# Two input blocks split among the plain tiles and copied in the second pair; GpSimd makes three lows of the second pair in one run

## The edit

Inputs 0 and 1 of the pairs get places of their own (`first_t1`, `first_t3_hi`, `first_t3_lo`), where their highs and lows are made during the plain tiles; the first two pairs read them there. ScalarE copies them into `xb` in the second pair's window (`move_t1` after its `keep`, `move_t3` between the third pair's splits 1 and 2), and TensorE waits for the copies in the third pair. For the second pair, ScalarE splits term 6 after terms 0 and 1, and GpSimd makes the lows of 0, 1 and 6 without a wait between them. VectorE's work in the plain tiles is put in another order, with the eight `norm_inputs` spread over the first two tiles.

```diff
+        _, first_t1 = overlay(("ahead_of_first_t1", [P, (KF + 17) * T], F32), ("first_t1", [P, 2, KH, TH], F32R))
+        _, first_t3_hi = overlay(("ahead_of_first_t3", [P, (KF - 2) * T], F32), ("first_t3_hi", [P, KH, TH], F32R))
+        _, first_t3_lo = overlay(("ahead_of_first_t3_lo", [P, (KF + 7) * T], F32), ("first_t3_lo", [P, KH, TH], F32R))
...
-        HIGH_ORDER = ((4, 6, 0, 1, 5, 2, 3), (0, 1, 2, 3, 4, 5, 6))
+        HIGH_ORDER = ((4, 6, 0, 1, 5, 2, 3), (0, 1, 6, 2, 3, 4, 5), (0, 1, 2, 3, 4, 5, 6))
...
+        def xb_part(c_, part, n):
+
+            if c_ == 0 and n < 2:
+                return first_t1[:, part]
+            if c_ == 1 and n < 2:
+                return (first_t3_hi, first_t3_lo)[part][:, :, :]
+            return xb[:, c_, part]
...
                     for n, j in POOL_LOWS:
-                        if j == 6 and n + 1 < NPAIR:
+                        if j == 6 and 1 < n < NPAIR - 1:
                             wait_sum(pool, l, f, n + 1, 1)
-                        elif j == 6:
+                        elif (n, j) == (2, 0):
+                            wait_sum(pool, l, f, 2, 1)
+                        elif j == 6 and n > 1:
                             wait(pool, h_ready, l, f * KF + TILE0 + n - 1)
...
+                    if n == 2 and c_ == 0:
+                        pe.wait_ge(t1_moved.sem, t1_moved.at(l, f))
+                    if n == 2 and c_ == 1:
+                        pe.wait_ge(t3_moved.sem, t3_moved.at(l, 2 * f + 1))
...
-                    if c_ != 6:
+                    if c_ in (2, 3):
                         act.wait_ge(split_used[SPLIT_SLOTS - 1], 2 * plain_end(l, f) + 1)
...
+            def move_t1(l, f):
+
+                act.wait_ge(xb_ready.sem, xb_ready.at(l, f * NTERM + 3))
+                act.activation(xb[:, 0], first_t1[:, :, :, :], ACT.Copy).then_inc(t1_moved.sem, 1)
+
+            def move_t3(l, f):
+
+                act.wait_ge(xb_ready.sem, xb_ready.at(l, f * NTERM + 4))
+                for part in range(2):
+                    act.activation(xb[:, 1, part], xb_part(1, part, 0), ACT.Copy).then_inc(t3_moved.sem, 1)
...
                 if n:
-                    term_split(l, f, n, 6)
+                    if n > 1:
+                        term_split(l, f, n, 6)
                     pair_high(l, f, n - 1)
                     keep(l, f, n)
+                    if n == 1:
+                        move_t1(l, f)
                 else:
-                    xb_split(l, f, 0)
                     term_split(l, f, 0, 3)
                     keep(l, f, n)
-                    xb_split(l, f, 1)
                     plain_tile(l, f, TILE0 - 1)
                     xb_split(l, f, 2)
                     plain_high(l, f, TILE0 - 1)
                     xb_split(l, f, 3)
                 if more:
-                    for j in range(6):
+                    for j in HIGH_ORDER[1] if n == 0 else range(6):
+                        if n == 1 and j == 2:
+                            move_t3(l, f)
                         term_split(l, f, n + 1, j)
...
                     plain_scale(l, f, TILE0 - 1)
-                    xb_low(l, f, 3)
                     term_low(l, f, 0, 3)
-                    xb_low(l, f, 4)
+                    xb_low(l, f, 5)
                     plain_product(l, f, TILE0 - 1)
-                    xb_low(l, f, 5)
                     term_sum(l, f, 1, 1)
                     xb_low(l, f, 6)
                     plain_low(l, f, TILE0 - 1)
...
+                plain_scale(l, f, 2)
+                plain_product(l, f, 2)
+                xb_low(l, f, 0)
+                plain_low(l, f, 2)
+                xb_low(l, f, 1)
+                input_sum(l, f, 1)
+                input_sum(l, f, 2)
+                plain_scale(l, f, 3)
+                xb_low(l, f, 2)
+                plain_product(l, f, 3)
+                input_sum(l, f, 3)
+                plain_low(l, f, 3)
+                xb_low(l, f, 3)
+                input_sum(l, f, 4)
+                plain_scale(l, f, 4)
+                xb_low(l, f, 4)
+                plain_product(l, f, 4)
+                plain_low(l, f, 4)
```

More of the change, by code:

```diff
@@ L338, in trunk_kernel @@
         outer_ready, inner_ready = sig("outer_ready", 2 * (3 * NPAIR - 1)), sig("inner_ready", 2 * (4 * NPAIR + 1))
+        t1_moved, t3_moved = sig("t1_moved", 2), sig("t3_moved", 2 * 2)
         kept_ready, c_ready = sig("kept_ready", 2 * NPAIR), sig("c_ready", 2 * NPAIR * len(C_ORDER))
@@ L407, in wait_pair @@
             eng.wait_ge(pair_loaded[u], 16 * ((2 * l + f) * (NPAIR // 2) + n // 2 + 1))
-        HIGH_ORDER = ((4, 6, 0, 1, 5, 2, 3), (0, 1, 2, 3, 4, 5, 6))
+        HIGH_ORDER = ((4, 6, 0, 1, 5, 2, 3), (0, 1, 6, 2, 3, 4, 5), (0, 1, 2, 3, 4, 5, 6))
         DVE_LOWS = ((0, 4), (0, 6), (0, 5), (0, 2), (0, 3)) + tuple((n, j) for n in range(1, NPAIR) for j in (2, 3, 4, 5))
-        POOL_LOWS = ((0, 0), (0, 1), (1, 0), (1, 1)) + tuple(
-            (m, j) for n in range(1, NPAIR) for m, j in ((n, 6), (n + 1, 0), (n + 1, 1)) if m < NPAIR)
+        POOL_LOWS = ((0, 0), (0, 1), (1, 0), (1, 1), (1, 6), (2, 0), (2, 1)) + tuple(
+            (m, j) for n in range(2, NPAIR) for m, j in ((n, 6), (n + 1, 0), (n + 1, 1)) if m < NPAIR)
         SUM_ORDER = ((3, 1, 2, 4), (1, 2, 4, 3), (3, 1, 2, 4))
@@ L421, in wait_high @@
         def wait_high(eng, l, f, n, j):
-            wait(eng, term_high, l, (f * NPAIR + n) * NTERM + HIGH_ORDER[n > 0].index(j))
+            wait(eng, term_high, l, (f * NPAIR + n) * NTERM + HIGH_ORDER[min(n, 2)].index(j))
         def wait_done(eng, l, f, n, j):
@@ L771, in pair_terms @@
                         for m, (w, part) in enumerate(((term_hi, 0), (term_hi, 1), (term_lo, 0))):
-                            mm = pe.matmul(ps[:, j, 0:TH], w[j][:, k, :], xb[:, c_, part, k, :],
+                            mm = pe.matmul(ps[:, j, 0:TH], w[j][:, k, :], xb_part(c_, part, n)[:, k, :],
                                            start=(k == 0 and m == 0), stop=(k == KH - 1 and m == 2))
@@ L1390, in xb_split @@
                         wait(act, t_ready, l, f * 4 + {6: 2, 0: 1, 1: 3, 3: 4}[c_] - 1)
-                    if c_ != 6:
+                    if c_ in (2, 3):
                         act.wait_ge(split_used[SPLIT_SLOTS - 1], 2 * plain_end(l, f) + 1)
-                act.activation(xb[:, c_, 0], xb_source(c_), ACT.Copy).then_inc(xb_high.sem, 1)
+                act.activation(xb_part(c_, 0, 0), xb_source(c_), ACT.Copy).then_inc(xb_high.sem, 1)
+            def move_t1(l, f):
[5 more added lines that the diff above has]
+                    act.activation(xb[:, 1, part], xb_part(1, part, 0), ACT.Copy).then_inc(t3_moved.sem, 1)
             def keep(l, f, n):
@@ L1447, in up @@
                     plain_tile(l, f, t)
+                    if t == 2:
+                        xb_split(l, f, 4)
                     plain_high(l, f, t)
                     if t == 2:
-                        xb_split(l, f, 4)
                         xb_split(l, f, 5)
-                    elif t == 3:
-                        xb_split(l, f, 6)
                     if t < TILE0 - 2:
@@ L1456, in up @@
                             split_high(g + t // 2 + 1, u, FULL_KT)
+                    if t == 2:
+                        xb_split(l, f, 6)
+                        xb_split(l, f, 0)
+                    elif t == 3:
+                        xb_split(l, f, 1)
                 for j in (4, 6, 0, 1, 5, 2):
@@ L1782, in plain_low, with norm_inputs @@
                 wait(dve, h_ready, l, f * KF + t)
-            def norm_inputs(l, f):
-                for k in range(KD):
+            def norm_inputs(l, f, *ks):
+                for k in ks:
                     half = slice(2 * (k // KH), 2 * (k // KH) + 2)
@@ L1796, in xb_low @@
                 wait(dve, xb_high, l, f * NTERM + i)
-                dve.tensor_tensor(xb[:, c_, 1], xb_source(c_), xb[:, c_, 0].bitcast(F32), ALU.subtract)\
+                dve.tensor_tensor(xb_part(c_, 1, 0), xb_source(c_), xb_part(c_, 0, 0).bitcast(F32), ALU.subtract)\
                    .then_inc(xb_ready.sem, 1)
@@ L1944, in up @@
             def up(l, f):
[L1946 to L1954, removed]
+                plain_scale(l, f, 0)
+                norm_inputs(l, f, 0)
+                plain_product(l, f, 0)
+                norm_inputs(l, f, 1)
+                plain_low(l, f, 0)
+                plain_scale(l, f, 1)
+                norm_inputs(l, f, 2)
+                plain_product(l, f, 1)
+                norm_inputs(l, f, 3)
+                plain_low(l, f, 1)
+                norm_inputs(l, f, 4, 5, 6, 7)
+                plain_scale(l, f, 2)
[16 more added lines that the diff above has]
+                plain_low(l, f, 4)
                 for i in SUM_ORDER[0]:
```

## The computation

```python
def swiglu(x, w_gu, w_down):
    gate, up = jnp.split(x @ w_gu, 2, axis=-1)
    return (jax.nn.silu(gate) * up) @ w_down

x = x + 0.5 * rmsnorm(swiglu(rmsnorm(x, n[0]), w1_gu[l], w1_down[l]), n[1])
...
x = x + 0.5 * rmsnorm(swiglu(rmsnorm(x, n[4]), w2_gu[l], w2_down[l]), n[5])
```

## Baseline

| what | value |
|---|---|
| time, median of 3 runs | 2149.25 us (2149.09 to 2149.68) |
| the profiled execution's own time | 2149.47 us |
| its span | 2147.7 us |
| TensorE matmul busy | 2108.6 us (98%) |
| VectorE busy | 1302.9 us (61%) |
| ScalarE busy | 941.8 us (44%) |
| GpSimd busy | 860.1 us (40%) |
| mean DMA rate | 105 GB/s |
| mean granted TensorE clock, share of full | 0.998 |

### Profiler output for the unedited kernel

The page is one execution under the profiler, slowest core; times in us unless marked ns, Lnnn a source line. Parts: engine busy times, 40 slices in busy tenths (PEclk is TensorE's granted clock), DMA queues, the critical chain, the costliest instruction groups (busy, mean ns, idle before and its releaser), DMA issues.

```text
span 2147.7 us, 43008 instructions
## 1 busy us (share of the span) xinstructions
PE 2108.6 (98%) x17095; PEld 2080.3 (97%) x17095; DVE 1302.9 (61%) x1995; ACT 941.8 (44%) x1727; POOL 860.1 (40%) x708
## 2 busy tenths in 40 slices
PE   8999999999999999999999999999999999999998
PEld 8999999999989999999999999999999899999998
DVE  5988700587367888840189885007863788888202
ACT  5445433442344554543354454334424454544333
POOL 3433344443315433344544334453432345333442
PEclk9999999999999999999999999999999999999999
DMA  5234442322234233442423345332222343344422
GB/s 152 81 110 127 148 140 85 92 79 72 67 97 138 70 89 116 131 158 85 118 61 89 110 126 169 115 109 66 80 69 60 97 138 89 89 120 123 157 87 75
DMA packets 389341, 224.54 MB, mean 105 GB/s; under 512 B 9780, under 2 KB 380264, under 8 KB 387880
## 3 DMA queue, kind: packets, MB, share of 16 engines
q1 hardware_dynamic: 372208, 213.19, 33.9%
q10 hardware_dynamic: 16952, 8.81, 1.4%
HBM read 200.41 MB, written 21.56 MB: 103 GB/s over the span
## 4 chain that ended last, share of the span: by engine, by line
PE 88%; DVE 7%; issue 3%; ACT 2%; POOL 1%; DMA 0%; DVEq 0%; SPq 0%; POOLq 0%; ACTq 0%
PE ps L715 54%; PE ps L772 28%; PE ps L947 1%; DVE x L1994 1%; DVE xb L1797 1%; DVE y L1988 1%; POOL w_lo L636 1%; DVE xs_lo L1748 1%; DVE w_lo L1852 0%; PE ps L1109 0%; PE ps L1126 0%; PE ps L1021 0%; DMA x_tok<-in_x_prompt_dram 0%; ACT o_hi L1627 0%; PE ps L1048 0%
## 5 line engine op out<-in xcount | busy, mean ns | idle before, releaser
L636 POOL TENSOR_TENSOR w_lo<-raw,w_hi 128x384 fp32r<-128x384 f32 (+1 forms) x452 | 558.1, 1244 | 677.3 <-ACT w_hi L1315 677.2
L1315 ACT ACTIVATE w_hi<-raw 128x384 fp32r<-128x384 f32 (+1 forms) x452 | 246.9, 559 | 455.9 <-PE ps L715 451.8
L772 PE MATMUL ps<-xb,w_hi 128*128 128x272 f32 x2048 | 388.3, 288 | 4.7 <-DVE w_lo L1852 4.4
L715 PE MATMUL ps<-xs_hi,w_hi 128*128 128x288 f32 (+1 forms) x1568 | 345.2, 292 | 5.0 <-DVE xs_lo L1748 4.2
L715 PE MATMUL ps<-xs_hi,w_lo 128*128 128x288 f32 (+1 forms) x1568 | 340.1, 288 | 0.0
L715 PE MATMUL ps<-xs_lo,w_hi 128*128 128x288 f32 (+1 forms) x1568 | 339.5, 288 | 0.0
L772 PEld LDWEIGHTS ps<-xb,w_hi 128*128 128x128 f32 x2048 | 321.4, 188 | 7.1 <-DVE w_lo L1852 3.7
L772 PE MATMUL ps<-xb,w_lo 128*128 128x272 f32 x1024 | 295.3, 288 | 0.0
L715 PEld LDWEIGHTS ps<-xs_hi,w_hi 128*128 128x128 f32 x1568 | 257.2, 188 | 12.2 <-DVE xs_lo L1748 6.2
L715 PE MATMUL ps<-h_hi,w_lo 128*128 128x256 f32 x1272 | 267.2, 289 | 0.0
L715 PE MATMUL ps<-h_lo,w_hi 128*128 128x256 f32 x1272 | 266.1, 288 | 0.0
(11 more groups left out here) (264 smaller groups left out, 3761.8 us busy)
## 6 DMA issues: line engine op xcount, KB each, us to landing
raw<-in_w_gu_dram SPq DMA_DIRECT2D x176, 512.0 KB, 4.2
raw<-in_w_in_dram SPq DMA_DIRECT2D x56, 512.0 KB, 3.8
raw<-in_w_down_dram SPq DMA_DIRECT2D x64, 384.0 KB, 3.4
raw<-in_w_down_dram SPq DMA_DIRECT2D x64, 320.0 KB, 3.1
h_away<-low_away SPq DMA_DIRECT2D x44, 272.0 KB, 4.5
h_lo<-h_away SPq DMA_DIRECT2D x8, 1088.0 KB, 7.5
raw<-in_w_out_dram SPq DMA_DIRECT2D x16, 512.0 KB, 3.9
ret_state<-in_state_ret_dram SPq DMA_DIRECT2D x8, 512.0 KB, 6.6
```

Source lines behind the costliest of these rows:

```text
L636: pool.tensor_tensor(lo, raw[:, u, k0:k0 + n, :], hi.bitcast(F32), ALU.subtract)\
L715: mm = pe.matmul(bank_part(bank, a), w, v[:, k, TOK[a]], start=(start and n == 0), stop=(stop and n == 2))
L772: mm = pe.matmul(ps[:, j, 0:TH], w[j][:, k, :], xb[:, c_, part, k, :], start=(k == 0 and m == 0), stop=(k == KH - 1 and m == 2))
L1315: act.activation(hi, raw[:, u, k0:k0 + n, :], ACT.Copy).then_inc(hi_split, 1)
```

## A guess before measuring

The prediction took TensorE, busy for 98% of the span, to bound the kernel. The third pair's start 1.5 us later gave 6 us in four passes, so 2155.0 us, with a range of 2149.5 to 2158.5 us.

## On the chip

The kernel needs nearly the same time, 0.33% more.

The kernel takes 2156.7 us after the change (median of 8 runs, 2154.71 to 2157.26), against 2149.57 us before, measured beside it (8 runs). The ratio is 1.0033, with a 95% interval of 1.0023 to 1.0042: 7.1 us slower, within 4.9 to 9.0 us. The span of the profiled execution went from 2147.7 to 2155.5 us.

What follows compares the result with a forecast made beforehand.

Steps and rivals of the forecast that it cites:

- The start of the third pair decides what a pass gains or loses.: Third pair waits for VectorE's low of its term 2, after ScalarE's split at 114.28; start about 115.6 us, first pass.
- GpSimd's run takes away a wait of 0.6 us per pass.: Second pair: GpSimd's run removes TensorE's wait of 0.6 us per pass on the sixth low.
- VectorE loses in waiting what it saves, and its chain comes 0.3 us later.: First pair: VectorE waits for input 2's split, so the last plain product comes at 97.2 instead of 96.90 us.
- the forecast's strongest way to the other side: First pair: VectorE runs 2 us earlier, term 2's split comes at 113.7, each pass gains 0.5 us; kernel takes 2147 us.
- The copies put 4.0 us ahead of term 2's split, 1.5 us per pass in the sum.: Third pair: ScalarE splits term 2 at 115.8 instead of 114.28; TensorE resumes 1.5 us later, 6 us in four passes.
- No later pair gives it back.: After the third pair's start: no later pair has a wait to give the four passes' 6 us back.

## Review

### Why the prediction was right

The forecast was 2155.0 us, slower by about 6 us; 2156.7 us was measured, 7.1 us slower than before. The main cause is the place of the copies of inputs 0 and 1 on ScalarE. They stand ahead of the split of the third pair's term 2, and TensorE cannot start that pair before VectorE's low of that term. With the three copies alone added to the old kernel at those places, with nothing waiting for them, the kernel took 2153.76 us, 4.3 us more. With the changed kernel's copies moved into ScalarE's idle places it took 2150.32 us, no slower than the old kernel by more than the measurement can tell. In each pass the third pair's term 2 was ready 1.46 us later after the change; the copies alone made it 1.06 us, and with the copies moved away 0.39 us were left, for VectorE's later chain ahead of them. By this path the change cost 5.8 us where 6 had been forecast. What the forecast did not have is a fall of TensorE's clock behind the longer wait. The steps of the forecast follow in bold.

**The start of the third pair decides what a pass gains or loses.** This held in every kernel. The table has the time from VectorE's last plain gate scale to its low of the third pair's term 2 (first pass), the difference to the old kernel times four passes, and the measured difference to the old kernel run beside it.

| kernel | gate scale to term 2's low, us | difference x 4, us | measured, us |
|---|---|---|---|
| before | 22.28 | | |
| before, GpSimd's run alone | 22.32 | +0.2 | +0.3 |
| before, copies alone | 23.34 | +4.2 | +4.3 |
| after | 23.74 | +5.8 | +7.1 |
| after, copies in idle places | 22.67 | +1.6 | +0.9 |
| after, product before input 2's low | 21.88 | -1.6 | -1.2 |
| after, both edits | 20.91 | -5.5 | -6.2 |

One stretch of 22 us in each pass carries the sign of the three differences that are clear of noise (the copies alone, the change, both edits) and the size of every one to within 1.3 us.

**GpSimd's run takes away a wait of 0.6 us per pass.** It did, and alone it was worth nothing: with the run added to the old kernel, it took 2149.7 us, and TensorE's idle time before the third pair grew from 0.39 to 1.25 us. A wait is worth its length only if the next wait does not end at a fixed time behind it.

**VectorE loses in waiting what it saves, and its chain comes 0.3 us later.** Two lows of 1.28 us left VectorE's list in the first pair, but it then stood idle for 1.48 us until ScalarE had split input 2, with the last plain product behind that low in its order, and for 1.12 us more until input 3 was split. The product came at 96.99 us where 97.2 had been forecast; from the gate scale that is 4.64 instead of 4.27 us, so 0.37 us later. With the product put ahead of that low, the changed kernel took 2148.19 us, about 8.5 us less. This is the forecast's strongest way to the other side, VectorE's chain running 2 us earlier through the first pair, for which it gave 2147 us. With the copies in idle places as well the kernel took 2143.28 us, 6.2 us less than the old one, where without the swap it had taken 2150.32 us. So this one line of order decided whether the early splits paid.

**The copies put 4.0 us ahead of term 2's split, 1.5 us per pass in the sum.** The copies took 1.92 and 2.00 us of ScalarE's time from start to start, close to the 2.0 us each that had been forecast. The split of term 2 came at 115.48 us where 115.8 had been forecast, since the last plain tile was done 0.28 us earlier in that trace. The low came 1.46 us later than before, against 1.5 forecast. The Trainium skill's "ScalarE: Activation LUTs", section "What ACT_TABLE_LOAD costs", puts an activation with immediate operands at 186 ns plus 0.833 ns for each element of a partition. By that, 1088 elements take an estimated 1.09 us and 2176 elements 2.00 us; the trace agrees with 1.10 and 2.02 us.

**No later pair gives it back.** From the third pair's start to the last matmul of the pairs TensorE took 147.9 us in each pass before. After the change it took 147.91 us in the first two passes, and 149.05 and 149.12 us in the last two. Nothing came back, and two passes lost more.

The forecast had no term for that further loss, and it was no part of the forecast's 6 us. In the profiled execution after the change, TensorE's granted clock fell to 0.50 of full speed, its lower level of 1.2 GHz, near the third pair's start in the third and fourth pass, where before it had stayed at 1.00. That cost 1.1 and 1.2 us. With the 5.8 us it makes 8.1 us, and the spans of the two profiled executions differ by 7.8 us. In the traces of all seven kernels the clock fell there in three of the five passes in which TensorE had waited 2.0 us or more ahead of the third pair, and in none of the 23 passes with a wait of up to 1.7 us. So the longer wait is the likely cause of the fall, but no experiment shows it by itself, and why two of the five passes kept the full clock stays open. How many such falls the executions without a trace had is not known.

### What to carry to other kernels

An engine's total idle time says little on where work can be put: these copies fit into idle places of 2.2 and 2.0 us a few us away, and cost 4.3 us where they stood, between a sum and the split that follows it. Before placing work, look in the timeline for the idle time ahead of each instruction, and ask what waits for that instruction. When work is taken off an engine that runs its list in order, look at what its next instruction waits for: the saving ends there, unless something that is ready is put first.

### What the runs showed of the hardware

Joining two copies into one saved little on ScalarE: one of 128x2176 held it for 1.92 us from start to start, two of 128x1088 for 1.00 us each. The 0.08 us between them were no reason to choose one form; where the copies stood mattered more than ten times as much (1.07 us per pass).

A wait of TensorE can cost more than its length. Behind waits of 2.31 us the granted clock fell from 1.00 to 0.50 in two of four passes, and these passes lost a further 1.1 and 1.2 us with the same matmuls.
